# A streaming encoder layer pair on eight cores: one input transfer, queries scored at once, a seventh gather buffer, a tail chunk one slot earlier

## The chip, the cores and the metric

One Trainium2 chip, all eight cores, one launch. Each core computes 32 of the 256 frames and needs nothing from the others. The time is the device time of the slowest core, in microseconds, median of several runs. All data are float32.

## The reference

Two layers, each a mixer over time and a channel mixer (PEER), on x of 256 frames by 1024 channels. A conditioning vector c gives six modulation vectors per layer.

```python
for l in range(DEPTH):                                   # DEPTH = 2
    mod = silu(c) @ ada_w[l] + ada_b[l]                  # sh1, sc1, g1, sh2, sc2, g2
    h = modulate(rmsnorm(x, norm1_g[l]), sh1, sc1)
    z = h @ w_in[l] + b_in[l]                            # 1024 -> 5120
    # conv branch: GLU, causal depthwise conv of width 31, LayerNorm, silu, @ w_conv_out
    # pool branch: trailing means over 2, 4, 8, 16 frames, per-group matmul, scale
    y = gates[0] * conv_out + gates[1] * pool_out
    x = x + g1 * (y @ w_out[l] + b_out[l])
    h = modulate(rmsnorm(x, norm2_g[l]), sh2, sc2)
    q = (h @ wq[l]).reshape(T, 8, 2, 128)                # 8 heads, two half queries
    s = einsum("thpk,hpnk->thpn", q, keys[l])            # 128 keys each
    # top 16 of each half, top 16 of their 256 sums -> expert number and softmax weight
    act = gelu(einsum("thkd,td->thk", u_tab[l][expert], h))
    x = x + g2 * einsum("thk,thkd->td", gw * act, v_tab[l][expert])
return rmsnorm(x, final_g)
```

So each frame takes 8 x 16 = 128 experts of 16384, and each expert is one row of u and one row of v.

## The kernel before

**Frames.** The conv reaches 30 frames back, so a core works on a window of 94 frames for its 32. In layer 0 the channel mixer is computed for 62 frames, in layer 1 for 32: 94 gathers in all.

**Weights.** Every weight comes as a chunk of 1 MB (128 partitions by 2048 floats), 124 chunks in the order of use (`STREAM`). SP issues them all into a ring of 14 slots (`RING`), one semaphore per slot, and waits for the slot's last user before each reuse: a count of matmul groups (`w_mm`), or the scores for the chunk of keys (`score_mm`), both raised by PE. SP takes its chunks strictly in order. In layer 0 the stream ends with four chunks of Q0, one of keys, four of Q1 (the two halves of the query projection) and four of a modulation vector; in layer 1 it is the same. The keys of layer 0 are chunk 53, counted from 0.

**Gathers.** One indirect transfer from POOL brings the 128 expert rows of one frame, u and v side by side, 8 KB per partition, 1 MB in all, into one of `GBUF` = 6 buffers (L421). It is issued as soon as its indices are there and the frame six before has been used (`v_mm`). The very last frame comes as two transfers of half rows (L430). The buffers' memory also holds the mixer's tiles between the gather loops (`flat`, `view`).

**The slot loop** (a slot is one frame). Per slot: PE broadcasts the frame's h over the partitions (`broadcast`, L1083), VectorE multiplies it with the gathered u and sums (L840), ScalarE applies gelu and scales the weights into `wz` (L564, L571), PE multiplies wz with the gathered v into an accumulating bank (L1104). PE's broadcast runs one slot ahead. Modulation chunks of later use are worked off between slots (`ADA_STEP`); the eight of (G1, SC2) of layer 1 are the `TAIL`: in slots 59, 60 and 61 of layer 0 PE does chunks ahead of that slot's v product, one after the loop, and two at the beginning of layer 1.

```python
TAIL_AT = {59: TAIL[0:1], 60: TAIL[1:3], 61: TAIL[3:5]}
...
                    if l == 0:
                        for chunk in TAIL_AT.get(i, ()):
                            ada_step(chunk)

                    pe.wait_ge(wz_ready, n + 1)
```

**From the queries to the first gather.** PE projects h into Q0 (L937); ScalarE copies the bank to `rows_sb` (L484), PE turns it (L952), ScalarE copies the turned queries to `q_t` (L534), and PE multiplies them with the keys (`scores`, L1025). VectorE then does the top-16 selections of that half (L729 to L742), the lookup of expert numbers (L789 to L802) and the softmax, whose exponential is on ScalarE (L543). PE turns the picked numbers (`turn_picks`, L1051), VectorE writes `idx` (L751), and POOL may start on the first half of the slots. The weights take the same way (`turn_gates`, L1060). Q1 gives the other half. PE's order before: Q0, Q1's first step, turn Q0, Q1's second step, scores of half 0, the rest of Q1, turn Q1, scores of half 1, the transposes of h (L1067), then picks and gates of both halves. In layer 1 a copy of x (L1033) stands ahead of Q1. ScalarE's order before: both query copies, the copy of h's rows (L538), then both exponentials. VectorE selects half 0, then half 1, then begins with the slots.

**Inputs.** ScalarE issues four transfers at the start (vectors, x, the mask, the inverse window counts; L437 to L440), and ScalarE, VectorE and POOL wait for all four.

Of the kernel before, what the change touches and what calls it, by code (L numbers as in the profile page):

```python
# [25 lines left out]
P = 128  # L26
D = 1024
SEQ = 256
DEPTH = 2
# [13 lines left out]
WIN = 94  # L43
# [5 lines left out]
RING = 14  # L49
GBUF = 6  # L50
NWZ = 4
# [38 lines left out]
V_FG = V_C + KD  # L90
NVEC = V_FG + KD


def build(nc, x, vectors, mask_in, inv_in, rows_dram, weights, experts, out):
    ctx = ExitStack()
    with ctx:
        def sb(name, shape, dt=F32):
            return ctx.enter_context(nc.sbuf_tensor(name, shape, dt))
# [5 lines left out]
        gather = sb("gather", [P, GBUF, CHUNK])  # L104
        x_t = sb("x_t", [P, KD, WIN])
        vecs = sb("vecs", [P, NVEC])
        mask = sb("mask", [P, WIN])
        inv = sb("inv", [P, len(WINDOWS), 64])
        ident = sb("ident", [P, P])
# [216 lines left out]


        TAIL = [(1, "ada", v, k) for _, v in BATCHES[6] for k in range(STEPS)]
        TAIL_AT = {59: TAIL[0:1], 60: TAIL[1:3], 61: TAIL[3:5]}

# [22 lines left out]
        def _(pool):  # L353
# [19 lines left out]

            pool.wait_ge(inputs_in, 64)
            for l in range(DEPTH):
# [59 lines left out]
        def _(act):  # L435

            act.dma_start(vecs[:, :], vectors[:, :]).then_inc(inputs_in, 16)  # L437
            act.dma_start(x_t[:, :, :], x[:, :, :]).then_inc(inputs_in, 16)
            act.dma_start(mask[:, :], mask_in[:, :]).then_inc(inputs_in, 16)
            act.dma_start(inv[:, :, :], inv_in[:, :, :]).then_inc(inputs_in, 16)  # L440
            act.wait_ge(inputs_in, 64)
            act.activation(c_act[:, :, :], vecs[:, V_C:V_C + KD].unsqueeze(2).broadcast_to([P, KD, 32]),
# [17 lines left out]
            for l in range(DEPTH):  # L460
# [6 lines left out]
                def copy_group(l, g):  # L467

                    n = number(l, g)
                    if g == POOL:  # L470
                        act.wait_ge(pool_mm, l + 1)
                    elif g == PEER_SUM:
                        act.wait_ge(v_mm, BEFORE[l] + TOKENS[l])
                    else:
                        act.wait_ge(w_mm, W_ORDER[(l, "w", g, STEPS - 1)] + 1)
                    if n >= 2:
                        act.wait_ge(group_turned, n - 1)
                    rows, width = tiles_of(l, g) * tokens_of(l, g), D // tiles_of(l, g)
# [47 lines left out]
                act.wait_ge(h2_ready, l * KD + KD)  # L526
                act.activation(h_parts[:, :, 0:s], h2[:, :, 0:s], ACT.Copy).then_inc(h_hi_ready, 1)
                for i, g in enumerate((Q0, Q1)):
                    if l == DEPTH - 1 and g == Q1:
                        act.wait_ge(x_rows_mm, 1)  # L530
                        act.activation(x_rows, ps[:, X_ROWS_BANK, 0:256], ACT.Copy)
                    copy_group(l, g)
                    act.wait_ge(group_turned, number(l, g) + 1)
                    act.activation(by_part(l, g, q_t[:, KD * i:KD * (i + 1), :]), all_turned(l, g),  # L534
                                   ACT.Copy).then_inc(group_read, 1)
                    act.drain().then_inc(q_ready, 1)
                act.wait_ge(rows_mm, l + 1)
                act.activation(h_rows[:, :].rearrange("p (b n) -> p b n", b=2), ps[:, ROWS_BANK:ROWS_BANK + 2, :],  # L538
                               ACT.Copy).then_inc(rows_ready, 1)
                for half in range(2):  # L540
                    here = slice(half * s // 2, (half + 1) * s // 2)
                    act.wait_ge(logits_ready, 2 * l + half + 1)
                    act.activation(expo[:, here], shifted[:, here], ACT.Exp).then_inc(expo_ready, 1)  # L543


# [34 lines left out]
        def _(dve):  # L580
# [4 lines left out]
            dve.tensor_tensor(ident4[:, :], ident2[:, 0:32], ident2[:, 32:64], ALU.add).then_inc(ident4_ready, 1)  # L585
            dve.wait_ge(inputs_in, 64)

# [289 lines left out]
        def _(pe):  # L877
# [77 lines left out]
            for l in range(DEPTH):  # L955
# [60 lines left out]
                def scores(half):  # L1016
# [10 lines left out]
                    last.then_inc(score_mm, 1)  # L1027
                if l == DEPTH - 1:

                    pe.wait_ge(x_sum, DEPTH)  # L1030
                    for j in range(KD):
                        q, i = divmod(j, 2)
                        last = pe.matmul(ps[q * 32:(q + 1) * 32, X_ROWS_BANK, i * P:(i + 1) * P],  # L1033
                                         x_t[:, j, WIN - OWN:], ident[:, :], start=True, stop=True)
                    last.then_inc(x_rows_mm, 1)
                project(l, Q1, h2, 0, only=range(1))
                turn(l, Q0)
                project(l, Q1, h2, 0, only=range(1, 2))
                scores(0)
                project(l, Q1, h2, 0, only=range(2, STEPS))  # L1040
                turn(l, Q1)
                scores(1)


                token_ident = {64: ident2, 32: ident4}[s]
# [10 lines left out]
                def turn_gates(half):  # L1056
                    pe.wait_ge(pick_w_ready, 2 * l + half + 1)
                    for a in range(2):
                        first, at_ = FIRST[l] + a, GATE_AT + half * 32
                        last = pe.matmul(ps[a * 64:(a + 1) * 64, PICK_BANK, at_:at_ + PAIRS[l]],  # L1060
                                         pick_w[:, half, :], token_ident[:, first:first + 2 * PAIRS[l] - 1:2],
                                         start=True, stop=True)
                    last.then_inc(gate_mm, 1)

                pe.wait_ge(h_lo_ready, l + 1)
# [52 lines left out]
def build_program(nc):  # L1118
    def given(name, shape):
        return nc.dram_tensor(name, shape, F32, kind="ExternalInput").ap()  # L1120
    args = [given("in_x", [P, KD, WIN]), given("in_vectors", [P, NVEC]), given("in_mask", [P, WIN]),
            given("in_inv", [P, len(WINDOWS), 64]), given("in_rows", [4, 512]),
            given("in_weights", [len(STREAM), P, CHUNK]),
            [given(f"in_experts{l}", [EXPERTS, 2 * D]) for l in range(DEPTH)],
            nc.dram_tensor("out_x", [P, 256], F32, kind="ExternalOutput").ap()]
    build(nc, *args)
# [67 lines left out]
```

## Time and profile before

| | |
|---|---|
| median of 3 runs | 699.91 us (699.78 to 701.05) |
| the profiled execution | 700.16 us, of which the span of its slowest core is 698.4 |
| spans of the eight cores | 692.0 to 698.4 us |
| PE busy | 66% of the span |
| VectorE, ScalarE, POOL busy | 39%, 19%, 16% |
| DMA | 230.15 MB in 32297 packets, mean 330 GB/s |

The span is from the first to the last instruction of the slowest core; the trace is of that core. Busy shares are averages over stages with different limits; DMA stands for the core's 16 DMA engines together. In the timeline a bracket behind an instruction tells how long its engine was idle before it and what ended that.

### The profile page before, as it was taken

What the parts mean: (1) busy time and instruction counts of PE and PEld (TensorE: products, weight loads), DVE (VectorE), ACT (ScalarE), POOL (GpSimd) and SP (SyncE); (2) the same over time, 40 slices, a digit from 0 to 9 for tenths busy, and PEclk for the clock granted to TensorE, in tenths of its full rate; (3) what the DMA queues carried; (4) which work ended last, traced back from release to release, by engine and by line L of the source; (5) the groups of instructions that cost most, each with busy time, mean ns of one, the idle gap of its engine ahead of it and who ended that gap; (6) DMA issues with size and microseconds to landing.
All of it is one profiled execution on the core that took longest, in us unless ns stands there. A gap on an engine that the chain in (4) does not pass through costs nothing.

```text
span 698.4 us, 6993 instructions; the slowest of 8 cores (692.0 to 698.4 us)
## 1 busy us (share of the span) xinstructions
PE 460.6 (66%) x2514; PEld 166.9 (24%) x2514; DVE 269.2 (39%) x585; ACT 132.3 (19%) x437; POOL 112.9 (16%) x147
## 2 busy tenths in 40 slices
PE   0579999775931657656776675558985463676764
PEld 0223333231421112111221221113333122231221
DVE  0023793213198223332233323334392217544433
ACT  0201113301011111111111211213135102222222
POOL 1000005000012211222122221310022003223320
PEclk9978888666775787798568977998997675695555
DMA  8999999999999999999999999998999999999994
GB/s 252 342 340 339 344 332 337 346 339 342 336 341 334 344 337 337 339 339 335 335 344 333 339 337 336 341 328 278 336 340 346 342 323 328 331 344 343 331 337 153
DMA packets 32297, 230.15 MB, mean 330 GB/s; under 512 B 3716, under 2 KB 3972, under 8 KB 4488
## 3 DMA queue, kind: packets, MB, share of 16 engines
q1 hardware_dynamic: 18008, 130.17, 54.8%
q0 software_dynamic: 13680, 98.57, 41.9%
q10 hardware_dynamic: 576, 0.97, 0.6%
q8 instruction: 20, 0.33, 0.2%
q14 instruction: 13, 0.11, 0.0%
HBM read 229.57 MB, written 0.13 MB: 329 GB/s over the span
## 4 chain that ended last, share of the span: by engine, by line
DMA 62%; PE 23%; DVE 7%; issue 3%; ACT 2%; DVEq 1%; SPq 1%; POOL 0%; ACTq 0%; POOLq 0%
DMA gather<-in_experts,idx 40%; DMA ring<-in_weights 18%; PE ps L937 12%; PE ps L1104 4%; PE ps L898 3%; DMA inv<-in_inv 3%; DVE product L840 2%; PE ps L1083 1%; PE ps L952 1%; ACT wz L571 1%; SPq L345 1%; DVE red L619 1%; ACT acts L564 0%; POOL gather L421 0%; PE ps L1025 0%
## 5 line engine op out<-in xcount | busy, mean ns | idle before, releaser
L840 DVE SCALAR_TENSOR_TENSOR product<-gather,ps 128x1024 f32<-128x1024 f32 x94 | 114.8, 1221 | 228.1 <-DMA gather<-in_experts,idx 214.6
L1104 PE MATMUL ps<-gather,wz 128*32 128x256 f32 (+1 forms) x504 | 117.5, 675 | 118.8 <-ACT wz L571 118.5
L937 PE MATMUL ps<-ring,gather 128*32 128x256 f32 (+2 forms) x768 | 165.0, 598 | 25.0 <-DMA ring<-in_weights 14.5
L421 POOL DMA_INDIRECT gather<-in_experts,idx x93 | 87.6, 942 | 396.1 <-PE ps L1104 252.2
L1083 PE MATMUL ps<-h_rows,sel 128*128 128x512 f32 x188 | 89.0, 566 | 0.0
L937 PEld LDWEIGHTS ps<-ring,gather 128*32 128x32 f32 (+2 forms) x768 | 56.0, 150 | 120.9 <-issue 96.1
L564 ACT ACTIVATE acts<-dots 128x1 f32<-128x1 f32 x94 | 19.1, 203 | 283.9 <-DVE product L840 283.9
L898 PE MATMUL ps<-ring,c_act 128*32 128x256 f32 x768 | 62.1, 466 | 2.3 <-DMA ring<-in_weights 2.2
L1104 PEld LDWEIGHTS ps<-gather,wz 128*32 128x32 f32 (+1 forms) x504 | 20.4, 145 | 169.9 <-ACT wz L571 167.6
L1083 PEld LDWEIGHTS ps<-h_rows,sel 128*128 128x128 f32 x188 | 37.5, 247 | 76.7 <-ACT sel L551 41.8
L484 ACT ACTIVATE rows_sb<-ps 128x512 f32<-128x512 f32 (+2 forms) x21 | 12.3, 587 | 168.0 <-PE ps L937 163.1
L898 PEld LDWEIGHTS ps<-ring,c_act 128*32 128x32 f32 x768 | 25.0, 128 | 46.4 <-issue 32.6
L884 PE MATMUL ps<-red,mean_w 128*128 128x64 f32 (+2 forms) x16 | 5.0, 406 | 40.6 <-DVE red L619 40.6
L571 ACT ACTIVATE wz<-gate_w,acts 128x2 f32<-128x2 f32 x94 | 27.8, 296 | 7.2 <-PE ps L1104 0.3
L665 DVE TENSOR_TENSOR product<-gather,vecs 128x992 f32<-128x992 f32 x24 | 28.8, 1241 | 1.0
L668 DVE TENSOR_REDUCE gather<-product 128x32 f32<-128x992 f32 x24 | 27.3, 1181 | 0.9
L551 ACT ACTIVATE sel<-ident 128x128 fp32r<-128x128 f32 x94 | 27.3, 293 | 0.0
L381 POOL TENSOR_TENSOR gather<-gather,mask 128x376 f32<-128x376 f32 (+1 forms) x4 | 4.1, 1035 | 128.8 <-ACT gather L491 128.8
L1051 PE MATMUL ps<-ident,pick_idx 128*64 128x31 f32 (+1 forms) x16 | 1.7, 289 | 31.6 <-DVE pick_idx L802 31.6
L952 PE MATMUL ps<-ident,rows_sb 128*128 128x128 f32 (+1 forms) x82 | 14.5, 305 | 5.2 <-ACT rows_sb L484 3.6
L619 DVE TENSOR_REDUCE red<-gather 128x64 f32<-128x512 f32 (+2 forms) x8 | 7.5, 943 | 24.2 <-ACT gather L449 21.3
L652 DVE SCALAR_TENSOR_TENSOR gather<-ps,vecs,gather 128x94 f32<-128x94 f32 (+1 forms) x16 | 3.7, 293 | 30.4 <-POOL gather L381 30.3
(138 smaller groups left out, 225.2 us busy)
## 6 DMA issues: line engine op xcount, KB each, us to landing
ring<-in_weights SPq DMA_DIRECT2D x124, 1024.0 KB, 32.2
gather<-in_experts,idx POOLq DMA_INDIRECT x93, 17.0
vecs<-in_vectors ACTq DMA_DIRECT2D x1, 400.0 KB, 8.9
x_t<-in_x ACTq DMA_DIRECT2D x1, 376.0 KB, 13.4
inv<-in_inv ACTq DMA_DIRECT2D x1, 128.0 KB, 19.6
out_x<-gather SPq DMA_DIRECT2D x1, 128.0 KB, 1.8
mask<-in_mask ACTq DMA_DIRECT2D x1, 47.0 KB, 16.5
gather<-in_experts,idx_single POOLq DMA_INDIRECT x2, 15.0
```

The costliest lines, as they stand in the source:

```text
L421: pool.indirect_dma_start(gather[:, n % GBUF, :], None, experts[l][:, :], bass.IndirectOffsetOnAxis(ap=idx[:, half, pair:pair + 1], axis=0 ...
L551: act.activation(sel[:, n % 2, :].rearrange("p (a b) -> p a b", a=2), ident2[:, m:m + 2].unsqueeze(2).broadcast_to([P, 2, 64]), ACT.Copy). ...
L564: act.activation(acts[:, i:i + 1], dots[:, i:i + 1], ACT.Gelu)
L571: act.activation(wz[:, n % NWZ, 63:65], gate_w[:, half, pair, :], ACT.Copy, scale=acts[:, i:i + 1]).then_inc(wz_ready, 1)
L665: dve.tensor_tensor(taps[b], windows, w.unsqueeze(1).broadcast_to([P, CONV_T, TAPS]), ALU.mult)
L668: dve.tensor_reduce(conv[:, j, t:t + CONV_T], taps[b], axis=AX.X, op=ALU.add)
L840: dve.scalar_tensor_tensor(product[:, 0, :].rearrange("p (b n) -> p b n", b=2), gather[:, n % GBUF, 0:D].rearrange("p (b n) -> p b n", b=2 ...
L898: last = pe.matmul(ps[q * 32:(q + 1) * 32, ADA_BANK, u * 256:(u + 1) * 256], c_act[:, k, :], ring[:, chunk_slot(chunk), w:w + 256], start= ...
L937: last = pe.matmul(ps[part * count:(part + 1) * count, bank, 0:width], src[:, k, at_:at_ + count], ring[:, slot, w:w + width], start=(k == 0),
L952: last = pe.transpose(dst, rows_sb[0:rows, n % 2, j * P:(j + 1) * P], ident[0:rows, 0:rows])
L1083: last = pe.matmul(ps[:, CAST_BANK + 2 * (n % 2) + half, :], sel[:, n % 2, :], h_rows[:, half * 512:(half + 1) * 512], start=True, stop=True)
L1104: last = pe.matmul(ps[q * s:(q + 1) * s, V_BANK, 0:width], wz[:, n % NWZ, 63 - col:63 - col + s], gather[:, n % GBUF, D + q * width:D + (q ...
```

## The change

The four inputs become one tensor of 1902 floats per partition, moved in one transfer; vecs, x_t, mask and inv are parts of it. [...] The first tail chunk is done in slot 58, and the following are spread as 1, 2, 1. PE turns and scores Q0 at once and projects Q1 in one piece after it; in layer 1 the picks of half 0 are turned right behind Q1's projection, in layer 0 they stay behind the transposes of h. ScalarE does half 0's exponential ahead of Q1's copy, and half 1's at the old place.

```diff
-GBUF = 6
+GBUF = 7
...
-        x_t = sb("x_t", [P, KD, WIN])
-        vecs = sb("vecs", [P, NVEC])
-        mask = sb("mask", [P, WIN])
-        inv = sb("inv", [P, len(WINDOWS), 64])
+        inputs = sb("inputs", [P, NINPUT])
+        vecs = inputs[:, 0:NVEC]
+        x_t = inputs[:, NVEC:NVEC + KD * WIN].rearrange("p (k t) -> p k t", k=KD)
+        mask = inputs[:, NVEC + KD * WIN:NVEC + (KD + 1) * WIN]
+        inv = inputs[:, NVEC + (KD + 1) * WIN:NINPUT].rearrange("p (w t) -> p w t", w=len(WINDOWS))
...
-        TAIL_AT = {59: TAIL[0:1], 60: TAIL[1:3], 61: TAIL[3:5]}
+        TAIL_AT = {58: TAIL[0:1], 59: TAIL[1:2], 60: TAIL[2:4], 61: TAIL[4:5]}
...
-            act.dma_start(vecs[:, :], vectors[:, :]).then_inc(inputs_in, 16)
-            act.dma_start(x_t[:, :, :], x[:, :, :]).then_inc(inputs_in, 16)
-            act.dma_start(mask[:, :], mask_in[:, :]).then_inc(inputs_in, 16)
-            act.dma_start(inv[:, :, :], inv_in[:, :, :]).then_inc(inputs_in, 16)
-            act.wait_ge(inputs_in, 64)
+            act.dma_start(inputs[:, :], inputs_dram[:, :]).then_inc(inputs_in, 16)
+            act.wait_ge(inputs_in, 16)
...
+                def exps(half):
+                    here = slice(half * s // 2, (half + 1) * s // 2)
+                    act.wait_ge(logits_ready, 2 * l + half + 1)
+                    act.activation(expo[:, here], shifted[:, here], ACT.Exp).then_inc(expo_ready, 1)
+
                 for i, g in enumerate((Q0, Q1)):
...
+                    if g == Q1:
+                        exps(0)
                     copy_group(l, g)
...
-                for half in range(2):
-                    here = slice(half * s // 2, (half + 1) * s // 2)
-                    act.wait_ge(logits_ready, 2 * l + half + 1)
-                    act.activation(expo[:, here], shifted[:, here], ACT.Exp).then_inc(expo_ready, 1)
-
+                exps(1)
...
-                project(l, Q1, h2, 0, only=range(1))
-                turn(l, Q0)
-                project(l, Q1, h2, 0, only=range(1, 2))
-                scores(0)
-                project(l, Q1, h2, 0, only=range(2, STEPS))
-                turn(l, Q1)
-                scores(1)
...
+                turn(l, Q0)
+                scores(0)
+                if l == DEPTH - 1:
...
+                project(l, Q1, h2, 0)
+                if l == DEPTH - 1:
+                    pe.wait_ge(ident4_ready, 1)
+                    turn_picks(0)
+                turn(l, Q1)
+                scores(1)
...
-                pe.wait_ge(ident4_ready, 1)
-                for half in range(2):
-                    turn_picks(half)
-                    turn_gates(half)
+                if l < DEPTH - 1:
+                    turn_picks(0)
+                turn_gates(0)
+                turn_picks(1)
+                turn_gates(1)
...
-    nc = bacc.Bacc("TRN2", target_bir_lowering=False, num_devices=1)
+    nc = bacc.Bacc("TRN2", target_bir_lowering=False, num_devices=1,
+                   dynamic_dma_scratch_size=8192)
```

The copy of x in layer 1 (`x_rows_mm`) moves with Q1: it stands behind the scores of half 0 and ahead of Q1.

## Rows read from the trace of the kernel before

**Rows 1.** The page: DMA share and rate in 40 slices of 17.46 us, and the bytes.

```profile
DMA  8999999999999999999999999998999999999994
GB/s 252 342 340 339 344 332 337 346 339 342 336 341 334 344 337 337 339 339 335 335 344 333 339 337 336 341 328 278 336 340 346 342 323 328 331 344 343 331 337 153
DMA packets 32297, 230.15 MB, mean 330 GB/s; under 512 B 3716, under 2 KB 3972, under 8 KB 4488
```

**Rows 2.** The page: the chain that ended last, shares of the span by engine.

```profile
DMA 62%; PE 23%; DVE 7%; issue 3%; ACT 2%; DVEq 1%; SPq 1%; POOL 0%; ACTq 0%; POOLq 0%
```

**Rows 3.** The page: DMA queues; q1 is SP's, q0 POOL's, q10 ScalarE's.

```profile
q1 hardware_dynamic: 18008, 130.17, 54.8%
q0 software_dynamic: 13680, 98.57, 41.9%
q10 hardware_dynamic: 576, 0.97, 0.6%
```

**Rows 4.** Chosen stretches: busy time by engine, PE clock, DMA share, GB/s.

```profile
0.00:4.00 4.00, 0.00 (x0) 0.00 (x0) 0.15 (x1) 0.57 (x1) 2.36 (x20) 1.00 0.41 105
4.00:22.00 18.00, 0.00 (x0) 0.00 (x0) 0.27 (x2) 0.97 (x2) 0.00 (x0) 1.00 0.99 305
20.00:200.00 180.00, 150.96 (x734) 59.22 (x734) 71.61 (x140) 32.44 (x72) 12.45 (x16) 0.79 1.00 340
240.00:460.00 220.00, 141.09 (x580) 40.75 (x578) 65.51 (x111) 36.36 (x156) 48.69 (x52) 0.80 0.99 338
470.00:474.00 4.00, 3.48 (x27) 1.13 (x24) 1.88 (x3) 0.70 (x3) 0.00 (x0) 1.00 0.51 203
474.00:500.00 26.00, 23.26 (x178) 9.00 (x177) 8.29 (x21) 6.11 (x12) 0.00 (x0) 0.87 0.97 313
572.00:600.00 28.00, 10.87 (x98) 6.19 (x92) 21.12 (x89) 4.38 (x11) 5.75 (x6) 0.56 0.99 316
680.00:690.00 10.00, 6.62 (x30) 2.03 (x30) 3.69 (x6) 1.51 (x8) 0.00 (x0) 0.50 0.89 275
```

**Rows 5.** The page: the four input transfers, KB each, us to landing.

```profile
vecs<-in_vectors ACTq DMA_DIRECT2D x1, 400.0 KB, 8.9
x_t<-in_x ACTq DMA_DIRECT2D x1, 376.0 KB, 13.4
inv<-in_inv ACTq DMA_DIRECT2D x1, 128.0 KB, 19.6
...
mask<-in_mask ACTq DMA_DIRECT2D x1, 47.0 KB, 16.5
```

**Rows 6.** The chain in order of time: start us, us, what.

```profile
127.93 34.52 DMA ring<-in_weights
...
542.12 34.48 DMA ring<-in_weights
```

**Rows 7.** Timeline of PE at the end of layer 0.

```profile
469.52 1.08 PE L1104 MATMUL ps<-gather,wz 128*64 128x512 f32 x4 [2.28 <-ACT wz L571]
...
471.19 1.07 PE L898 MATMUL ps<-ring,c_act 128*32 128x256 f32 x16
```

**Rows 8.** Timeline of SP's queue from 472 us.

```profile
472.32 0.33 SPq L345 DMA_DIRECT2D ring<-in_weights  x1
```

**Rows 9.** DMA from 472 to 474 us: packets, and the one queue that moved.

```profile
DMA packets 42, 0.29 MB, mean 143 GB/s; under 512 B 7, under 2 KB 7, under 8 KB 7
...
q0 software_dynamic: 42, 0.29, 34.0%
```

**Rows 10.** Timeline of PE: the scores of layer 1's first queries.

```profile
571.63 1.09 PE L1025 MATMUL ps<-ring,q_t 128*32 128x128 f32 x16
```

**Rows 11.** Timeline of POOL: first gathers of each layer, first refill of layer 1.

```profile
206.84 1.11 POOL L421 DMA_INDIRECT gather<-in_experts,idx  x1 [84.89 <-DVE idx L751]
...
584.92 0.97 POOL L421 DMA_INDIRECT gather<-in_experts,idx  x1 [56.27 <-DVE idx L751]
...
601.35 0.93 POOL L421 DMA_INDIRECT gather<-in_experts,idx  x1 [9.33 <-PE ps L1104]
```

More of the change, by code:

```diff
@@ L91, with build @@
 NVEC = V_FG + KD
-def build(nc, x, vectors, mask_in, inv_in, rows_dram, weights, experts, out):
+NINPUT = NVEC + (KD + 1) * WIN + 64 * len(WINDOWS)
+def build(nc, inputs_dram, rows_dram, weights, experts, out):
     ctx = ExitStack()
@@ L372, in _ @@
                                base=0, pattern=[[-1, P]], channel_multiplier=1).then_inc(consts_ready, 1)
-            pool.wait_ge(inputs_in, 64)
+            pool.wait_ge(inputs_in, 16)
             for l in range(DEPTH):
@@ L585, in _ @@
             dve.tensor_tensor(ident4[:, :], ident2[:, 0:32], ident2[:, 32:64], ALU.add).then_inc(ident4_ready, 1)
-            dve.wait_ge(inputs_in, 64)
+            dve.wait_ge(inputs_in, 16)
             def copy_mod(b):
@@ L1027, in scores @@
                     last.then_inc(score_mm, 1)
[L1028 to L1035, printed above, removed]
-                project(l, Q1, h2, 0, only=range(1))
-                turn(l, Q0)
-                project(l, Q1, h2, 0, only=range(1, 2))
-                scores(0)
-                project(l, Q1, h2, 0, only=range(2, STEPS))
-                turn(l, Q1)
-                scores(1)
                 token_ident = {64: ident2, 32: ident4}[s]
@@ L1063, in turn_gates @@
                     last.then_inc(gate_mm, 1)
+                turn(l, Q0)
+                scores(0)
+                if l == DEPTH - 1:
+                    pe.wait_ge(x_sum, DEPTH)
+                    for j in range(KD):
+                        q, i = divmod(j, 2)
+                        last = pe.matmul(ps[q * 32:(q + 1) * 32, X_ROWS_BANK, i * P:(i + 1) * P],
+                                         x_t[:, j, WIN - OWN:], ident[:, :], start=True, stop=True)
+                    last.then_inc(x_rows_mm, 1)
+                project(l, Q1, h2, 0)
[4 more added lines that the diff above has]
+                scores(1)
                 pe.wait_ge(h_lo_ready, l + 1)
@@ L1120, in given @@
         return nc.dram_tensor(name, shape, F32, kind="ExternalInput").ap()
-    args = [given("in_x", [P, KD, WIN]), given("in_vectors", [P, NVEC]), given("in_mask", [P, WIN]),
-            given("in_inv", [P, len(WINDOWS), 64]), given("in_rows", [4, 512]),
+    args = [given("in_inputs", [P, NINPUT]), given("in_rows", [4, 512]),
             given("in_weights", [len(STREAM), P, CHUNK]),
@@ L1169 @@
                for v in (norm1_g, b_in, conv_b, conv_ln_g, conv_ln_b, pool_scale, b_out, norm2_g, ada_b, conv_w)]
-    vectors = np.ascontiguousarray(np.concatenate(vectors + [columns(c[0]), columns(final_g)], axis=1))
+    vectors = np.concatenate(vectors + [columns(c[0]), columns(final_g)], axis=1)
     experts = [np.concatenate([np.asarray(peer_u[l]), np.asarray(peer_v[l])], axis=1) for l in range(DEPTH)]
@@ L1181 @@
         in_maps.append({
-            "in_x": np.ascontiguousarray(window.T.reshape(KD, P, WIN).transpose(1, 0, 2)),
-            "in_vectors": vectors,
-            "in_mask": np.ascontiguousarray(np.broadcast_to((t >= 0).astype(np.float32), (P, WIN))),
-            "in_inv": np.ascontiguousarray(np.broadcast_to((1.0 / counts).astype(np.float32),
-                                                               (P, len(WINDOWS), 64))),
+            "in_inputs": np.ascontiguousarray(np.concatenate([
+                vectors, window.T.reshape(KD, P, WIN).transpose(1, 0, 2).reshape(P, KD * WIN),
+                np.broadcast_to((t >= 0).astype(np.float32), (P, WIN)),
+                np.broadcast_to((1.0 / counts).astype(np.float32).reshape(1, -1), (P, 64 * len(WINDOWS)))], axis=1)),
             "in_rows": rows, "in_weights": weights, **{f"in_experts{l}": experts[l] for l in range(DEPTH)}})
-    nc = bacc.Bacc("TRN2", target_bir_lowering=False, num_devices=1)
+    nc = bacc.Bacc("TRN2", target_bir_lowering=False, num_devices=1,
+                   dynamic_dma_scratch_size=8192)
     build_program(nc)
```

## The prediction

> **What bounds the kernel now.** I read the page first. No engine is full (PE, the fullest, is busy for 66%), and the DMA line is full from the second slice to the last but one [rows 1]. The chain of waits then names transfers for 62% of the span, gathers and weights [rows 2]. So the question is how many bytes move and at what rate. The queue table says 230.15 MB in all, of which the weight queue carries 130.17 and the gather queue 98.57 [rows 1, 3]. A table of chosen stretches gives the rate: 340 GB/s where only weights move (20 to 200 us), 338 in the first gather loop [rows 4]. At 340 GB/s the 230.15 MB need 676.9 us. The span is 698.4, so 21.5 us are lost against that rate, and the stretches say where. A loss is width x (340 - rate) / 340: 2.8 us in 0 to 4; 1.9 in 4 to 22; 1.3 in 240 to 460; 1.6 in 470 to 474, 2.1 in 474 to 500; 2.0 in 572 to 600; 1.9 in 680 to 690; the last 8.4 us move almost nothing. These sum to 21.9, as the stretches' rates are rounded. Only what fills one of these holes, or shortens the tail, can move the end; everything else is cover.
>
> What the other engines do is covered like this. PE waits for its first instruction until the inputs are in (the last was issued at 2.15 and took 19.6 us, [rows 5]), but later stands waiting for a weight chunk issued at 127.93 until 162.49 us [rows 6], so time that PE gains ahead of that is given back. In layer 1 a chunk issued at 542.12 lands at 576.65 [rows 6]: 34.5 us, 11 chunks at 3.1 us, are queued ahead of PE. Numbers without a group are from the timeline of the same stretch, read in the same way. The profiled execution took 700.16 us for a span of 698.4 and the runs' median is 699.91; I sum against the former and subtract the same from the latter.
>
> **The change, part by part.**
>
> *One input transfer.* The four transfers land 8.9, 13.4, 16.5 and 19.6 us after issue at 0.75, 1.19, 1.67 and 2.15 us, so at 9.7, 14.6, 18.2 and 21.7 [rows 5]. The mask has 47 KB and still comes 3.6 us behind x. The input queue has 576 packets, 36 per engine, and a weight chunk has 18008 / 124 = 145, 9 per engine [rows 3]: it fits that an engine takes one input packet and one 8 KB weight packet in turn, 8 turns per input. One transfer of 1902 x 4 = 7.6 KB per partition is 8 turns of 15.8 KB. At 340 / 16 = 21.2 GB/s per engine these take 6.0 us; the first transfer's 8 turns of 11.4 KB take 4.3 by that count and landed after 8.9, so 4.6 is the start, and the new one lands about 10.6 after its issue, at 11.4 us: 10.3 earlier. [...] PE can then begin at about 16, but its first phase needs eight chunks behind the inputs, 9.36 MB, which by the page's first two slices are in at 32 us [rows 1]; that phase, 9.2 us long from 26.8 now, then ends near 32 and not 36, 4 us earlier. All of that is hidden by the wait that ends at 162.49. What counts is the rate: 305 GB/s over 4 to 22 us. Removing 27 short packets per engine gives back between nothing and the 1.9 us; I take 0.8, as the dip at the very start has little to do with packet size.
>
> *One tail chunk in slot 58.* In the trace SP waited 53.7 us for a free ring slot and issued at 472.32, when PE had done the first tail chunk (471.19 + 1.07) [rows 7, 8]. That chunk took 5.9 us to land, and in 472 to 474 only 42 gather packets moved, at a share of 34% [rows 9]. With that chunk in slot 58, PE does it right after its broadcast of about 467.3, in the 2.28 us in which it waits for wz ahead of 469.52 [rows 7]; so the slot is free at 468.4, 4 us earlier, and the hole of 470 to 474 gets 1 MB to move, worth 3.1 us. It can give back the 1.6 us, at most 1.8 with the first 2 us of the next stretch, and at least 0; I take 1.6. The other slots are free at the times of now or about 1 us earlier: slot 61 has one chunk of 0.97 us in front of its last product (479.19) in place of two. This moves layer 1's compute up by 1 us, which the queue of 11 chunks hides. Queued behind the moved chunk on PE are slot 58's product and broadcast 60; neither waits, as the idle time is longer than the chunk.
>
> *Queries turned and scored first.* Layer 1: Q0 ends at 562.04; copy, turn and second copy (0.39, 0.69, 0.38 with 0.5 of hand-overs) bring the scores to about 564.3 in place of 571.63, as the keys chunk lands one chunk ahead of Q1's first (566.83) [rows 10]. VectorE's selection starts 7.3 us earlier and its indices are ready at 575.1 in place of 582.45. Now PE stands in Q1, whose last chunk lands at 576.65 and ends at 578.24, and turns the indices right then. Gather 0 goes at about 579.1 in place of 584.92 [rows 11]. Half 1's selection was held until 585.14 because the exponential stood on ACT behind h_rows (583.01 to 584.03); it now waits only for its scores at 581.1, so the first slot product, and the refill of 601.35 [rows 11], come 3.9 us earlier. Layer 0: scores(0) ends near 187.0 and not 189.9, but Q1 as a whole then ends near 196.3, and its copy has the exponential ahead of it, which waits for logits until 198 (200.84 before, less 2.9); half 1's scores end at 202.3 in place of 197.8, and as the indices are turned after them the gathers start about 2.5 us earlier than 206.84 [rows 11]. The keys' ring slot is freed 4.4 us later. SP's next chunk waits behind it. The keys are chunk 53, so 53 + 14 = 67 are issued by then; the slices' rates give 67.2 MB at 202.3, less 0.97 of inputs 63.2 chunks landed [rows 1]: 3.8 chunks, 11.8 us of work, which covers it; without that cover it would cost 4.4.
> Are the earlier gathers worth anything? The queue is never empty there, so their hiding is complete except in the thin stretch of 572 to 600 (316 GB/s): the last weights run out engine by engine, then six gathers stand alone until 601.35. Bounds: 0 and the 2.0 us. With gathers from 579, a seventh of them and refill at 597.4 half of it should go: 1.0.
>
> *Seventh buffer.* In the loops a deeper queue can give 0 to 1.3 us (338 against 340), at the end 0 to 1.9: the last gather is issued a slot earlier but its bytes come in the same order. I take 0.2 for all of it. POOL's issues of 0.94 us stay [rows 11]. The tail from the last landing (688.60) to the end of the span, 9.8 us, is as before.
>
> [...]
>
> Sum: 0.8 + 1.6 + 1.0 + 0.2 = 3.6 us. 700.16 - 3.6 = 696.6 against the profiled time, 699.91 - 3.6 = 696.3 against the median; I give 696.4.
>
> **Rivals.**
> - *More than half of every hole goes.* 1.9 + 1.8 + 2.0 + 1.3 = 7.0 gives 692.9. For it: the filled hole is followed by 26 us at only 313 GB/s, which a chunk more in the queue may lift too. Against: 4 to 22 contains the start-up. Chance 0.15.
> - *The edits do what they say and nothing is seen.* The engines that lag, not the sum of bytes, could set every landing; in 470 to 474 the laggards never stood idle, and filling the others' holes is then worth nothing. Against it: the 34% that were busy moved 143 GB/s, 143 / (0.34 x 16) = 26 each in place of 21 [rows 9], so the total is shared and a hole is a loss. Time 699.9, or 698.7 with the small terms. Chance 0.16.
> - [...] Chance 0.06. [...]
> - *Slower: the early chunk delays the last gathers.* It shares each engine with gathers 59 to 61. A lagging engine has 8 packets of 8 KB more to pass at 26 GB/s, 2.5 us; the last dot moves from 475.83 to at most 478.3. That decides only if PE's 1 us and the 11-chunk queue don't hide it, and then gives 699.91 + 2.5 - 1.0 = 701.4. Chance 0.06.
>
> **How the numbers follow.** The sum's case has 0.57. The smallest difference that a measurement of this kernel can tell is about 0.2%, 1.4 us. Faster by more: 0.57 + 0.15 = 0.72; within: 0.16; slower: 0.12. The sum's own range is 694.5 to 698.4. For 8 in 10 it reaches down to near the larger gain, 693.2, and up over the case of no difference, 700.5; the slower cases and the far end of the first rival are left out.
>
> **What would show it.** Inputs land at 11 to 12 us, and 4 to 22 us rise from 305 towards 320 GB/s. SP issues near 468 in place of 472.32 and 470 to 474 stand above 300. The first gather of layer 1 is issued about 8 us earlier (5.8 and what the bytes gained), and 572 to 600 rise to about 328. Q1's last chunk lands near 574.2. The last gather lands near 685, the tail stays 9.8 us. I am wrong if those landings don't move though the holes are filled, if POOL's issues grow above 0.94 us or wait on anything but products, or if a hole opens at 500 to 520 because slots are freed too late.

## The result and the profile after

The changed kernel takes 698.20 us (median of 7 runs, 697.73 to 699.38), the kernel before 699.91 us (7 runs, 699.34 to 701.05). The ratio is 0.9978, 95% interval 0.9968 to 0.9988: faster by 1.5 us, 0.8 to 2.2. (The ratios here and below are those of the record, with their own intervals; they are not exactly the quotients of the medians, which here would give 0.9976.) Forecast were 3.5 us. The sign and the range held, and the size missed: less than half of it came.

The page of the slowest core, which is now core 7 (before it was core 5):

```profile
span 697.1 us, 6989 instructions; the slowest of 8 cores (692.3 to 697.1 us)
...
DMA  8999999999999999999999999999999999999993
GB/s 270 345 341 339 346 323 346 337 338 346 334 335 338 336 336 340 345 334 333 337 331 342 344 343 333 334 341 330 301 342 340 336 334 344 339 334 331 329 339 139
...
q10 hardware_dynamic: 144, 0.97, 0.5%
...
DMA 64%; PE 22%; DVE 6%; ACT 3%; issue 3%; SPq 1%; DVEq 1%; POOL 0%; ACTq 0%
```

The two big queues moved the packets and bytes of [rows 3]; the input queue has 144 packets and not 576. The digits of the DMA line show the same full row, without the 8 in slice 28. The thin stretches of [rows 4], columns as there:

```profile
0.00:4.00 4.00, 0.00 (x0) 0.00 (x0) 0.15 (x1) 1.28 (x1) 2.36 (x20) 1.00 0.57 164
4.00:22.00 18.00, 5.90 (x66) 2.76 (x66) 1.76 (x3) 4.45 (x7) 0.00 (x0) 1.00 1.00 312
470.00:474.00 4.00, 3.53 (x27) 1.09 (x24) 1.23 (x2) 0.70 (x3) 0.00 (x0) 1.00 0.99 315
474.00:500.00 26.00, 18.05 (x138) 6.50 (x140) 8.70 (x19) 5.51 (x11) 0.00 (x0) 0.87 0.99 311
572.00:600.00 28.00, 13.73 (x110) 6.25 (x100) 16.95 (x65) 5.30 (x14) 8.19 (x9) 0.62 1.00 340
680.00:690.00 10.00, 7.72 (x38) 2.31 (x38) 4.92 (x8) 2.33 (x11) 0.00 (x0) 0.50 0.62 216
```

470 to 474 went from 203 to 315 GB/s and 572 to 600 from 316 to 340. 4 to 22 went only to 312, and 474 to 500 stayed at 311. But this is another core than in [rows 4], so I averaged the rates over all eight cores in both traces: 4 to 22 us went from 307 to 312 (worth 0.3 us at 340 GB/s), 460 to 500 from 320 to 332 (1.4), 500 to 572 from 341.8 to 340.3 (-0.3), 572 to 600 from 322 to 334 (1.0), 600 to 680 from 339.1 to 336.7 (-0.6). That is 1.8 us of bytes won by 680 us. The last slot's product on VectorE starts at 687.3 before and 686.1 after in the mean, and on the slowest core at 690.0 and 688.7. The last gather for which VectorE waits is in at 687.1 on core 7 (688.6 before on core 5), not near 685.

What answers to [rows 5], [rows 7] and [rows 8], and VectorE's last two dots of layer 0 (a dot is its product of one frame's h with the gathered rows of u), all of core 7 (page; timelines of PE, SP and VectorE):

```profile
inputs<-in_inputs ACTq DMA_DIRECT2D x1, 951.0 KB, 9.9
```

```profile
468.31 1.07 PE L901 MATMUL ps<-ring,c_act 128*32 128x256 f32 x16
...
471.27 1.07 PE L901 MATMUL ps<-ring,c_act 128*32 128x256 f32 x16
...
477.39 1.07 PE L901 MATMUL ps<-ring,c_act 128*32 128x256 f32 x16
482.81 1.97 PE L1108 MATMUL ps<-gather,wz 128*64 128x512 f32 x4 [4.35 <-ACT wz L574]
```

```profile
469.44 3.29 SPq L347 DMA_DIRECT2D ring<-in_weights  x2
```

```profile
474.50 1.22 DVE L843 SCALAR_TENSOR_TENSOR product<-gather,ps 128x1024 f32<-128x1024 f32 x1 [2.34 <-DMA gather<-in_experts,idx]
...
480.93 1.22 DVE L843 SCALAR_TENSOR_TENSOR product<-gather,ps 128x1024 f32<-128x1024 f32 x1 [5.20 <-DMA gather<-in_experts,idx]
```

VectorE's last two dots of layer 0 in the trace before (core 5):

```profile
473.35 1.22 DVE L840 SCALAR_TENSOR_TENSOR product<-gather,ps 128x1024 f32<-128x1024 f32 x1 [1.23 <-DMA gather<-in_experts,idx]
...
475.83 1.22 DVE L840 SCALAR_TENSOR_TENSOR product<-gather,ps 128x1024 f32<-128x1024 f32 x1 [1.25 <-DMA gather<-in_experts,idx]
```

The input, one transfer of 951.0 KB (128 partitions of 1902 floats), is there 9.9 us after its issue at 0.75. The first tail chunk runs at 468.31, and SP issues at 469.44 in place of 472.32. But the last dot waits 5.2 us for its gather and starts at 480.93, where it started at 475.83 before. PE is idle for 4.35 us ahead of the last product. Over the cores the last dot of layer 0 moved from 475.6 to 479.0, 3.4 us later.

What answers to [rows 10] and [rows 11], and the end of Q1:

```profile
565.13 0.67 PE L1028 MATMUL ps<-ring,q_t 128*32 128x128 f32 x16 [0.74 <-DMA ring<-in_weights]
...
577.33 1.56 PE L940 MATMUL ps<-ring,gather 128*32 128x256 f32 x16 [0.49 <-DMA ring<-in_weights]
578.83 0.29 PE L1037 MATMUL ps<-ident,pick_idx 128*64 128x16 f32 x4
```

Q1's last chunk in the trace before (core 5), and POOL's gathers after:

```profile
576.65 1.55 PE L937 MATMUL ps<-ring,gather 128*32 128x256 f32 x16 [2.21 <-DMA ring<-in_weights]
```

```profile
579.62 0.98 POOL L423 DMA_INDIRECT gather<-in_experts,idx  x1 [49.09 <-DVE idx L754]
...
587.14 0.94 POOL L423 DMA_INDIRECT gather<-in_experts,idx  x1 [0.27 <-issue]
597.43 0.94 POOL L423 DMA_INDIRECT gather<-in_experts,idx  x1 [9.34 <-PE ps L1108]
```

The scores, the picks and the seven gathers stand in the order of the forecast: scores right behind Q0, picks at once behind Q1's last chunk, gathers from 579.62, refill at 597.43. POOL's issues take 0.94 us and follow each other at 0.27. But Q1's last chunk is not early: it starts at 577.33, not at 574.2. Over the cores it starts at 575.2 before and 575.3 after, and on all eight PE waits for that chunk's transfer in both traces. This although the weight queue had moved more by then: 126.89 MB by 575 us in the mean of the cores, 126.31 before, with all the gathers of layer 0 moved in both. Those 0.58 MB are 1.7 us at 340 GB/s. So the bytes were ahead and the landing was not, which the prediction named as a sign of being wrong; the section on the prediction comes back to it.

### The profile page after: what moved, and what is told of

Its sections match the earlier page's. It is cut to its first block, busy times and chain, and to the rows that moved or that the text cites. A ratio compares the mean times of both kernels' runs of the same rounds, so it can differ in the third digit from the quotient of the medians.

```text
span 697.1 us, 6989 instructions; the slowest of 8 cores (692.3 to 697.1 us)
## 1 busy us (share of the span) xinstructions
PE 456.9 (66%) x2514; PEld 164.6 (24%) x2514; DVE 269.4 (39%) x585; ACT 132.2 (19%) x437; POOL 114.7 (16%) x147
## 4 chain that ended last, share of the span: by engine, by line
DMA 64%; PE 22%; DVE 6%; ACT 3%; issue 3%; SPq 1%; DVEq 1%; POOL 0%; ACTq 0%
DMA gather<-in_experts,idx 45%; DMA ring<-in_weights 19%; PE ps L940 13%; PE ps L1108 4%; DVE product L843 2%; PE ps L901 1%; PE ps L955 1%; SPq L347 1%; PE ps L1087 1%; PE ps L1028 1%; ACT wz L574 1%; ACT rows_sb L483 1%; ACT acts L567 0%; POOL gather L423 0%; DVE red L622 0%
## 5 line engine op out<-in xcount | busy, mean ns | idle before, releaser
L1108 PE MATMUL ps<-gather,wz 128*32 128x256 f32 (+1 forms) x504 | 121.1, 695 | 122.3 <-ACT wz L574 122.3
L940 PE MATMUL ps<-ring,gather 128*32 128x256 f32 (+2 forms) x768 | 151.3, 569 | 26.9 <-DMA ring<-in_weights 15.0
L1087 PE MATMUL ps<-h_rows,sel 128*128 128x512 f32 x188 | 91.6, 580 | 0.0
L940 PEld LDWEIGHTS ps<-ring,gather 128*32 128x32 f32 (+2 forms) x768 | 53.0, 145 | 115.3 <-issue 85.8
L901 PE MATMUL ps<-ring,c_act 128*32 128x256 f32 x768 | 66.1, 481 | 14.6 <-DMA ring<-in_weights 14.6
L668 DVE TENSOR_TENSOR product<-gather,inputs 128x992 f32<-128x992 f32 x24 | 29.3, 1262 | 1.0
L383 POOL TENSOR_TENSOR gather<-gather,inputs 128x376 f32<-128x376 f32 (+1 forms) x4 | 4.2, 1039 | 129.6 <-ACT gather L490 129.6
L596 DVE COPY product<-ps 128x512 f32<-128x512 f32 (+1 forms) x8 | 4.7, 588 | 27.0 <-PE ps L901 26.6
## 6 DMA issues: line engine op xcount, KB each, us to landing
inputs<-in_inputs ACTq DMA_DIRECT2D x1, 951.0 KB, 9.9
```

Source lines behind the costliest of these rows:

```text
L668: dve.tensor_tensor(taps[b], windows, w.unsqueeze(1).broadcast_to([P, CONV_T, TAPS]), ALU.mult)
L901: last = pe.matmul(ps[q * 32:(q + 1) * 32, ADA_BANK, u * 256:(u + 1) * 256], c_act[:, k, :], ring[:, chunk_slot(chunk), w:w + 256], start= ...
L940: last = pe.matmul(ps[part * count:(part + 1) * count, bank, 0:width], src[:, k, at_:at_ + count], ring[:, slot, w:w + width], start=(k == 0),
L1087: last = pe.matmul(ps[:, CAST_BANK + 2 * (n % 2) + half, :], sel[:, n % 2, :], h_rows[:, half * 512:(half + 1) * 512], start=True, stop=True)
L1108: last = pe.matmul(ps[q * s:(q + 1) * s, V_BANK, 0:width], wz[:, n % NWZ, 63 - col:63 - col + s], gather[:, n % GBUF, D + q * width:D + (q ...
```

## The experiments

Four groups of runs, each on one chip with runs of the kernel before beside it. Each chip is its own measure: the kernel before took 709.12, 708.87, 701.84 and 709.14 us in the four. Rates are means over the eight cores unless a fence shows one core. Intervals are 95%. Microseconds of a ratio are those of the kernel before on the same chip.

**First group: each part alone.** The edits are the corresponding lines of the diff above, put into the kernel before: the one input transfer; the line

```diff
-        TAIL_AT = {59: TAIL[0:1], 60: TAIL[1:3], 61: TAIL[3:5]}
+        TAIL_AT = {58: TAIL[0:1], 59: TAIL[1:2], 60: TAIL[2:4], 61: TAIL[4:5]}
```

; the order of queries on PE and ScalarE; and `GBUF = 7` with `dynamic_dma_scratch_size=8192`, which the expectations call the room for descriptors.

> The kernel before with the one input transfer alone. Theory of holes (each part gives back what its own thin stretch gains in bytes, to the end): the rate of 4 to 22 us rises from a mean of 307 over the cores to 312, as in the changed kernel, and the time falls by 0.3 us, too little to be told. As predicted (0.8 us): 699.1. [...]

Measured 0.9998 (0.9984 to 1.0012). 4 to 22 us ran at 304 GB/s, and at 302, 300 and 301 in the three runs of this group that kept four transfers. So some 0.2 us at most, and none of it seen at the end.

> The kernel before with the tail chunks in slots 58 to 61 as 1, 1, 2, 1 alone. Theory of holes: the hole of 470 to 474 us is filled on all cores, the time falls by 1.4 to 1.6 us, to 698.4. Rival, given back: the chunk takes turns with the last gathers, the last dot of layer 0 moves from about 476 to 479 or later, layer 1 starts later, and of the 1.5 us less than 0.5 reaches the end: 699.5 to 700.

Measured 0.9986 (0.9973 to 0.9998), 1.0 us. Its trace shows the filled hole and the price of it. Stretches of the slowest core of the run with the new input alone, then of this one:

```profile
472.00:496.00 24.00, 17.54 (x166) 6.76 (x166) 11.10 (x22) 7.61 (x20) 0.00 (x0) 0.98 0.79 250
496.00:504.00 8.00, 8.00 (x34) 2.70 (x31) 1.28 (x5) 0.10 (x1) 0.00 (x0) 0.85 1.01 315
584.00:600.00 16.00, 7.74 (x66) 4.02 (x58) 11.05 (x50) 1.90 (x4) 3.85 (x4) 0.61 0.98 323
```

```profile
472.00:496.00 24.00, 16.97 (x148) 6.23 (x152) 7.43 (x12) 5.62 (x17) 0.00 (x0) 0.91 0.98 317
496.00:504.00 8.00, 7.62 (x37) 2.61 (x38) 3.72 (x11) 1.80 (x3) 0.00 (x0) 0.64 1.01 325
584.00:600.00 16.00, 6.37 (x50) 3.73 (x50) 12.57 (x55) 2.47 (x7) 5.67 (x6) 0.50 0.79 259
```

The hole behind 472 is filled (250 to 317 GB/s), and a new one is at 584 to 600, at 259 in place of 323. Over the cores 460 to 500 won 18 GB/s (308 to 327, 2.2 us), and 500 to 572 lost 4 (338 to 334, 0.9 us) and 572 to 600 lost 7 (320 to 314, 0.5 us). The last dot of layer 0 came 4.5 us later (480.6 to 485.1) and the first gather of layer 1 at the same time (591.3 both). On its slowest core SP had issued its last chunk by 565.75, the weight queue was alone at work in 584 to 592, and POOL's first gather was issued at 592.74; 592 to 596 ran at 83 to 84 GB/s:

```profile
592.00:594.00 2.00, 0.40 (x4) 0.30 (x4) 1.69 (x11) 0.00 (x0) 0.98 (x1) 0.50 0.22 84
594.00:596.00 2.00, 0.00 (x0) 0.00 (x0) 1.78 (x11) 0.00 (x0) 1.67 (x2) 0.50 0.37 83
```

So the weights had run ahead of the compute: they were about all moved before there was an index to gather by.

> The kernel before with the new order of queries, scores, exponentials and picks alone. Theory of holes: the first gather of layer 1 at about 579 in place of 585, 572 to 600 us rise from a mean of 322 towards 334, and the time falls by 1.0 us. Rival: gathers that start earlier only move the same bytes, and the rate of 600 to 680 falls by as much: within 0.3 us of before.

Measured 0.9987 (0.9976 to 0.9998), 0.9 us. The first gather went at 585.8 in place of 591.3 in the run of the input alone, and 572 to 600 ran at 332 in place of 320. The later stretch, 600 to 680, did not fall (334 GB/s in both). The forecast's term of 1.0 us fits, though the interval only just leaves out no gain.

> The kernel before with seven gather buffers and the room for descriptors of 8192 bytes alone. Theory of holes: 0.2 us less, nothing that can be told. Rival, the room costs something or the seventh gather in flight lowers the rate (600 to 680 us fell from a mean of 338.7 to 336.9 in the changed kernel, 0.4 us): 0.4 to 1 us more.

Measured 1.0008 (0.9994 to 1.0022), no difference that can be told. The pages give the median time to landing of a gather: 17.4 us with six buffers (the input's run), 21.9 with seven: 4.5 us more, of which one more gather ahead is 3.1 by estimate (1.05 MB at the 335 GB/s of 240 to 460 us on this chip). POOL's issues stay at 0.94 us. With the old order of queries 572 to 600 ran at 330 GB/s here and at 320 in the run of the input, and no time came of it; so the higher rate of that stretch in the run of the queries does not by itself show a gain either, and that rests on the measured time.

**Second group: the changed kernel with one part taken back.**

> The changed kernel itself, so that the others of this group can be set against it on one chip. The four parts alone gave ratios of 0.9998, 0.9986, 0.9987 and 1.0008; if parts add, 0.9979, as it had at first (0.9978).

Measured 0.9961 (0.9946 to 0.9976), 2.8 us (2.4 by the medians). That is more than on the first chip, and nearer to the 3.5 of the forecast.

> [...] If the seventh buffer costs what it seemed to alone (ratio 1.0008, not told from none), this is 0.0008 below the changed kernel, about 0.9970 of before, and the rate of 600 to 680 us comes back from 336.9 to the 338.7 of before. If the seventh buffer gives the 0.2 us of the prediction: 0.9981. [...]

```diff
-GBUF = 7
+GBUF = 6
```

Measured 0.9956 (0.9941 to 0.9971), the same as with seven.

> The changed kernel with the tail chunks back in slots 59 to 61. If parts add: 0.9992. If the chunk's bytes are given back ahead of layer 1's first gathers unless those come early (in the run of the tail alone the rate of 582 to 600 us fell to about 264 GB/s), the tail chunk is worth more here than alone, 1.0 to 1.5 us, and this is at 0.9993 to 1.0000. If it is worth nothing: 0.9979.

Measured 0.9980 (0.9964 to 0.9997). By these ratios the tail chunk is worth 0.0019 in this company, and was worth 0.0014 alone; the intervals with and without it overlap.

> The changed kernel with the old order of queries, exponentials and picks. If parts add: 0.9992. If tail chunk and early gathers need each other, a hole opens at 575 to 600 us as in the run of the tail alone (below 320 GB/s) and the whole is near 1.0000. If the early gathers are worth nothing: 0.9979.

Measured 0.9987 (0.9976 to 0.9999). The new order is worth 0.0026 here, and was worth 0.0013 alone. Stretches of the slowest core, first the changed kernel, then this one:

```profile
472.00:496.00 24.00, 17.84 (x148) 6.10 (x144) 7.58 (x13) 5.81 (x17) 0.00 (x0) 0.93 0.93 293
496.00:504.00 8.00, 6.55 (x29) 2.49 (x31) 4.81 (x13) 1.80 (x3) 0.00 (x0) 0.57 1.01 333
584.00:600.00 16.00, 7.08 (x58) 3.74 (x50) 8.56 (x37) 3.69 (x7) 6.59 (x7) 0.50 1.01 325
```

```profile
472.00:496.00 24.00, 16.72 (x154) 6.51 (x156) 7.99 (x13) 6.01 (x16) 0.00 (x0) 0.91 0.99 330
496.00:504.00 8.00, 7.60 (x42) 2.57 (x34) 3.16 (x10) 0.91 (x2) 0.00 (x0) 0.85 0.98 326
584.00:600.00 16.00, 6.36 (x50) 3.73 (x50) 12.13 (x55) 2.41 (x7) 5.75 (x6) 0.50 0.74 235
```

584 to 600 is at 235 GB/s without the new order (301 over the cores, 335 with it). The hole of the tail alone is back. So the two edits belong together: one moves the hole from the layers' border to the wait for layer 1's first indices, and the other closes it there. That their gains are larger together than alone is only hinted at, as the intervals overlap. The hole itself stands in both traces that have the early chunk and the old order (297 and 301 GB/s over the cores), and in none of the others, of which the lowest had 320.

**Third group: more of the tail.**

> The kernel before, for its trace beside the traces of this series: the span is near 707 us where the first was 698.4. Theory of the moved hole: a mean rate over the cores near 300 GB/s in 472 to 496 us and a second thin stretch behind 576, but no stretch under 300 GB/s in 584 to 600. Otherwise the 280 GB/s that the tail chunk alone showed there would be a thing of the chip.

The chip was faster than the two others (span 698.2 us). 472 to 496 us ran at 296 GB/s, 584 to 600 at 328: no such hole.

> The changed kernel with all four last tail chunks in slot 61, none after the loop, none at the beginning of layer 1. In the changed kernel PE stands idle for 4.35 us there until the last gather is in, about four chunks of 1.07 us. Theory of holes: three ring slots are free 8 to 13 us earlier, 480 to 500 us rise from about 325 to 338 GB/s, 0.8 us less than the changed kernel: ratio 0.995 to 0.997. Theory given back: the start of layer 1 is set by the last gather, which the weights delay; it comes no earlier, so the bytes won are lost again behind 500 us: the same as the changed kernel, 0.996 to 0.998.

```diff
+        TAIL_AT = {58: TAIL[0:1], 59: TAIL[1:2], 60: TAIL[2:4], 61: TAIL[4:8]}
...
-                if l == 1:
-                    ada_step(TAIL[6])
...
-                else:
-                    ada_step(TAIL[7])
...
-                    ada_step(TAIL[5])
```

Measured 0.9958 (0.9942 to 0.9975).

> As the one above, but with tail chunks from slot 56 on (1 in each of 56 to 60, 3 in 61). Theory of holes: the hole is filled already, so the same time as above. Theory given back: more weights take turns with the last five gathers, the last dot of layer 0 moves from about 484 to 486 or later, layer 1's first gather goes later by as much, and the time is 0.5 to 1.5 us above the one with slots 58 to 61.

```diff
+        TAIL_AT = {56: TAIL[0:1], 57: TAIL[1:2], 58: TAIL[2:3], 59: TAIL[3:4], 60: TAIL[4:5], 61: TAIL[5:8]}
```

Measured 1.0015 (1.0005 to 1.0025): slower than the kernel before, and 3.4 us above the version with slots 58 to 61 by the medians. Stretches of the slowest cores, first that version, then this one, and the latter's PE at the border:

```profile
472.00:496.00 24.00, 17.22 (x152) 6.98 (x150) 9.93 (x21) 6.21 (x14) 0.00 (x0) 0.86 1.00 323
496.00:504.00 8.00, 8.00 (x40) 2.89 (x38) 0.24 (x2) 1.26 (x5) 0.00 (x0) 1.00 1.02 346
584.00:600.00 16.00, 6.17 (x33) 3.86 (x32) 12.20 (x50) 4.32 (x11) 4.75 (x6) 0.50 0.99 339
```

```profile
472.00:496.00 24.00, 14.56 (x104) 5.15 (x102) 6.21 (x10) 4.56 (x12) 0.00 (x0) 0.73 0.99 327
496.00:504.00 8.00, 5.95 (x16) 2.06 (x18) 3.71 (x11) 1.65 (x3) 0.00 (x0) 0.53 0.39 141
584.00:600.00 16.00, 6.28 (x42) 4.53 (x42) 10.56 (x49) 3.30 (x6) 6.61 (x7) 0.61 0.98 329
```

```profile
477.29 1.98 PE L1104 MATMUL ps<-gather,wz 128*64 128x512 f32 x4 [3.57 <-ACT wz L574]
...
483.04 1.97 PE L1104 MATMUL ps<-gather,wz 128*64 128x512 f32 x4 [0.76 <-ACT wz L574]
...
489.33 1.08 PE L1104 MATMUL ps<-gather,wz 128*64 128x512 f32 x4 [0.87 <-ACT wz L574]
...
498.05 2.83 PE L940 MATMUL ps<-ring,gather 128*64 128x512 f32 x6 [2.24 <-DVE gather L645]
```

The last three products of layer 0 stand at 477.29, 483.04 and 489.33, some 6 us apart. The dots show the same: 469.10, 475.41, 481.16 and 487.45, 5.8 to 6.3 us apart, where those from 455.68 to 465.03 came 3.1 apart in the mean. In 471 to 483 us the weight queue moved 2.56 MB and the gather queue 1.49, together 339 GB/s. The last dot of layer 0 moved from 479.1 to 485.8 in the mean. By about 498 the slots freed by the tail are refilled, and PE only begins the first projection of layer 1, so 496 to 504 falls to 141 GB/s here (178 over the cores, 339 in the other). So the price of an early chunk, which the prediction had as a rival, is real: it is paid in the last gathers, and with two slots more it is larger than the whole gain.

> The version of slots 58 to 61 with all eight tail chunks, and six gather buffers. The seventh buffer has cost 0.0008 alone and 0.0005 in the changed kernel, neither told from none; if that is real, this is the fastest, 0.9950 to 0.9965; if not, the same as with seven.

Measured 0.9963 (0.9948 to 0.9977), as with seven.

**Fourth group.**

> The changed kernel again, beside three of its variants on one chip. It had 0.9978 on the first chip and 0.9961 on the second, where the kernel before took 9 us longer and left larger holes (304 GB/s in 460 to 500 us in place of 320). If the size of the holes of before sets the gain, it is near 0.9978 where before is near 700 and near 0.9961 where it is near 709.

Measured 0.9964 (0.9948 to 0.9979).

> The changed kernel with six gather buffers, again. If the seventh buffer costs 0.0005 to 0.0008, this is that much below the changed kernel beside it; if it is worth nothing, the same within 0.0005.

Measured 0.9966 (0.9952 to 0.9980). With 1.0008 alone and 0.9956 beside 0.9961 and 0.9963 beside 0.9958 that makes four comparisons without a difference.

> All four last tail chunks in slot 61. It had 0.9958 on a chip where before took 702 us. Theory of holes: 0.8 us, 0.0011, below the changed kernel beside it. Theory given back: the same as the changed kernel.

Measured 0.9956 (0.9940 to 0.9973). It is the lowest ratio of its group, as 0.9958 was of the third, but its interval overlaps with the changed kernel's, and by the medians it is the slower of the two (706.74 and 706.18 us). No difference is shown. 460 to 500 ran at 328 GB/s in both: the slots that are free earlier bring no more bytes.

> One tail chunk in slot 58, none in 59, one in 60, six in 61, so that fewer weights take turns with the last three gathers. Theory given back: the last dot of layer 0 comes 1 to 2 us earlier than in the version with slots 58 to 61 as 1, 1, 2, 4, and the start of layer 1 with it; the six chunks of 1.07 us may take that back from PE's side. The hole at 474 to 478 opens again by about 1 us. Both together: within 0.0005 of the changed kernel. Theory of holes: 1 us, 0.0015, slower than the one with 1, 1, 2, 4.

```diff
+        TAIL_AT = {58: TAIL[0:1], 60: TAIL[1:2], 61: TAIL[2:8]}
```

Measured 0.9981 (0.9966 to 0.9996). The hole reopened far more than I expected: 480 to 488 ran at 232 GB/s over the cores, 460 to 500 at 302 in place of 328. That is 3.1 us of bytes, while by the ratios 1.2 us of time went. The second chunk runs only ahead of slot 60's product, and on the slowest core its slot is free 8 us after the first one's (476.2 and 484.2), where 1.05 MB at this chip's 335 GB/s last 3.1. The last dot came no earlier (484.3, and 484.2 with 1, 1, 2, 4), and on that core the six chunks of slot 61, 5.39 us from 485.36, hold the last product back to 490.67. So this variant lost on both sides, and whether a gather can be protected at all is not shown by it.

## Why the prediction was wrong in size

*The accounting* by stretches at 340 GB/s found the holes, and filling two of them moved the end. The step that failed is to count the bytes of each filled hole as time at the end ("everything else is cover"). In the first pair of traces the holes gave 2.7 us of bytes where the sum had 3.6: 0.3, 1.4 and 1.0 for input, tail chunk and queries in place of 0.8, 1.6 and 1.0, and nothing for the 0.2 of the seventh buffer. Of the 2.7, 0.9 were lost again in 500 to 680, and of the 1.8 that were left the last slot's product shows 1.2. In this pair an advance in bytes reached the end only as far as no later stretch ran thinner, and as it was an advance of the landing. I had asked for cover for PE's time and for neither of these.

*Bytes and landings.* The trace keeps, for each transfer, the 16 marks that raise its semaphore as its shares land; 16 fits one for each of the 16 DMA engines that the page counts. PE starts at the last: for Q1's last chunk of layer 1 on core 7 of the changed kernel, the last mark is at 577.29 us and PE's product at 577.33. For that chunk (119, counted from 0), mean of cores 4 to 7, whose marks are complete, in us:

| run | first share | mean | last share |
|---|---|---|---|
| before | 573.1 | 574.0 | 574.6 |
| changed | 570.5 | 572.5 | 575.0 |
| input alone | 581.2 | 582.4 | 583.8 |
| tail alone | 579.2 | 580.6 | 583.0 |
| changed, old tail, second group | 581.9 | 583.0 | 584.4 |
| changed again, second group | 578.7 | 580.5 | 583.7 |

With the early tail chunk the mean share lands 1.5 to 2.5 us earlier and the last one between 0.8 us earlier and 0.4 us later. So with the hole filled the first share ran further ahead (2.0 to 3.2 us), and the last one set the landing nearly as before. The second rival (chance 0.16) had it that lagging engines and not the sum of bytes set every landing. The marks of this chunk agree with it, though they show shares and not engines; yet the end did move, so it is not the whole account, and how an advance of the mean share turns into the time that was gained is open.

*Input.* The landing at 10.7 us (forecast 11.4) held. PE begins earlier, at 15.08 for 26.13 us on the slowest cores, but its first phase does not end near 32: it waits for its last chunk until 33.91 and ends at 35.84, with 36.02 before (36.0 and 35.3 over the cores). It cost nothing, as the forecast had nothing resting on it. The term of 0.8 us is the one that failed outright: 0.3 by the rate, and in the run of it alone no difference that can be told (0.9998). The low rate of 4 to 22 us was for the most part not that of short packets: with 144 input packets in place of 576 it went from 307 to 312 over the cores.

*Tail chunk.* The slot was free when forecast, the hole filled (1.4 of the 1.6 us over the cores), and the end got 1.0 us alone and 1.3 in company on the slower chips. I gave its delay of the last gathers a case of its own at 0.06, with the last dot at 478.3 at most. It is not another case but a part of this one: 3.4 us in the mean, at 480.93 on the slowest core. I had counted one chunk's 8 packets on a lagging engine, but the queue of weights stays filled from then on: on the slowest core SP issues four chunks in 470 to 480 us, and in 470 to 481 the weights move 2.92 MB and the gathers 0.67. The marks of slot 61's gather show where it is paid: the first share lands at 470.6 before and 470.1 after, the last at 475.5 and 478.2 (means of the cores with complete marks, eight and six). So the first shares land as before, and the last ones, beside those weights, 2.7 us later. PE's 1 us from slot 61 never came, since the product waits for the gather.

*Queries.* Right in the order of its steps and near in size (1.0 forecast, 0.9 measured alone, 572 to 600 up by 1.0 us of bytes). The first gather moved by 5.3 us in the mean (583.3 to 578.0), close to the 5.8 of the reordering; the further 2.4 that I put on it for bytes were not there, because the picks are turned behind Q1's last chunk, and that chunk landed no earlier.

*Seventh buffer.* Forecast 0.2, measured none in four comparisons. *Room for descriptors:* of the 0.12 for slower, 0.06 was the author's chance that the room set by `dynamic_dma_scratch_size=8192` makes POOL wait in its issues. No run shows where such a wait would begin. What they show are issues of 0.94 us in the middle, 0.27 apart in the changed kernel with seven in a row as in the kernel before with six; 0.30 to 0.31 apart with the seventh buffer alone, and 0.30 on the same chip in the run of the tail alone, which is without that setting; and no difference in time that can be told (1.0008).

*What stays open.* The changed kernel had 0.9978 on the first chip and 0.9961 and 0.9964 on two where before takes 709 us. With the holes there larger (460 to 500 us at 300 to 308 GB/s in the runs of the old tail, 320 on the first chip) there is more to win, which fits; but a third chip with before at 702 us and 310 GB/s in that stretch was only tried with the other tails. Also open is why 600 to 680 ran 2.4 GB/s lower after the change on the first chip; taking the seventh buffer back did not raise it on the others. Each part's own gain is near the smallest difference that these runs can tell, so the split of the total among the parts is rough.

## What to carry to other kernels

When DMA is the bound, list the stretches that run under the steady rate, and ask of each whether the next stage can use the advance: here 2.7 us of filled bytes became 1.2 us at the last slot. Look at when the last share of a later transfer lands, before and after: here the mean share came 1.5 us earlier and the last 0.4 us later. Ask of each filled hole where the queue will be dry next, and move that stage's start together with it, as the early gathers did for the early chunk. A prefetch put beside the last transfers of a stage can delay them: one chunk filled the hole, moved the last dot by 3.4 us and gained about 1 us; two slots more moved it by another 6.7 on another chip and cost over 3 us.

## What the runs showed of the hardware

Chips differ more than the change does. The steady rate (22 to 200 us, mean over the cores) was 338 to 339 GB/s where the kernel before takes 700 to 702 us and 334 to 335 where it takes 709. Second, with weights queued throughout (tail chunks from slot 56 on) the last dots of layer 0 came 5.8 to 6.3 us apart, where 3.1 was the mean from 455.68 to 465.03 of the same trace: weights and gathers moved 2.56 and 1.49 MB side by side in 471 to 483 us, and the total stayed at 339 GB/s. Third, the shares of one 1 MB transfer land at different times. For chunk 119 (cores 4 to 7) the first and the last share are 1.5 to 2.7 us apart in five traces with the old tail, where 472 to 496 us ran at 279 to 312 GB/s over the cores, and 3.8 to 5.1 in five with the early chunk, where it ran at 321 to 334.
